# Gate and up products of every expert tile split in two, with load semaphores of their own

## The diff under test

All tiles but the last get what the last had: first the gate product, eight steps of 256 columns, then the up product, eight steps of 256 columns. Each half waits for its own loads. The hidden transpose of the tile before stands between the two, behind the wait for the up weights. SyncE asks for the two gate loads of a slot pair when the gate product has read them (`gate_done`), and for the two up loads when the up product has (`gu_done`); the order of the loads in a tile goes from gate, up, gate, up to gate, gate, up, up.

```diff
-        gu_in = [sem(f"gate_up{s}_loaded") for s in range(SLOTS + 2)]
+        gate_in = [sem(f"gate{s}_loaded") for s in range(SLOTS + 2)]
+        up_in = [sem(f"up{s}_loaded") for s in range(SLOTS + 2)]
+        gate_done = sem("gate_done")
...
+            def gate_weights(s, e, used):
+
+                wait(sp, gate_done, used)
+                sp.dma_start(gu_w[s][:, 0:BLOCK], eg[e]).then_inc(gate_in[s], 16)
+
+            def up_weights(s, e, used):
+                wait(sp, gu_done, used)
+                sp.dma_start(gu_w[s][:, BLOCK:], eu[e]).then_inc(up_in[s], 16)
+
             def gate_and_up(s, e, used):
-
-                wait(sp, gu_done, used)
-                sp.dma_start(gu_w[s][:, 0:BLOCK], eg[e]).then_inc(gu_in[s], 16)
-                sp.dma_start(gu_w[s][:, BLOCK:], eu[e]).then_inc(gu_in[s], 16)
+                gate_weights(s, e, used)
+                up_weights(s, e, used)
...
             for i in range(3, TILES - 1):
-                for h, s in enumerate(slots_of(*tiles[i])[0]):
-                    gate_and_up(s, 2 * i + h, i - 2)
+                for load in (gate_weights, up_weights):
+                    for h, s in enumerate(slots_of(*tiles[i])[0]):
+                        load(s, 2 * i + h, i - 2)
...
-            for h, s in enumerate(last):
-                sp.wait_ge(gu_done, TILES - 3)
-                sp.dma_start(gu_w[s][:, 0:BLOCK], eg[NE - 2 + h]).then_inc(last_gate_in[h], 16)
-            for h, s in enumerate(last):
-                sp.dma_start(gu_w[s][:, BLOCK:], eu[NE - 2 + h]).then_inc(gu_in[s], 32)
-            for h, s in enumerate(last):
-                down_weights(s, NE - 2 + h, TILES - 3)
+            for load in (gate_weights, up_weights, down_weights):
+                for h, s in enumerate(last):
+                    load(s, NE - 2 + h, TILES - 3)
...
-            act.wait_ge(last_gate_done, 1)
+            act.wait_ge(gate_done, TILES)
...
                 wait(pe, hid_done, i - 1)
-                w = []
                 slots, m = slots_of(n, u)
+                w = [gu_w[s].rearrange("p (m k f) -> p m k f", m=2, k=KD) for s in slots]
                 for s in slots:
-                    pe.wait_ge(gu_in[s], m * 32)
-                    w.append(gu_w[s].rearrange("p (m k f) -> p m k f", m=2, k=KD))
-                for k in range(KD):
-                    if k == KD // 2 and between is not None:
-                        between()
-                    for h in range(2):
-                        r = slice(h * ROWS, (h + 1) * ROWS)
-                        ins = pe.matmul(gu[u % 2][r, :], xeT[:, u % 2, k, r], w[h][:, :, k, :],
-                                        start=(k == 0), stop=(k == KD - 1))
-                ins.then_inc(gu_done, 1)
+                    pe.wait_ge(gate_in[s], m * 16)
+                for up in range(2):
+                    if up:
+                        for s in slots:
+                            pe.wait_ge(up_in[s], m * 16)
+                        if between is not None:
+                            between()
+                    for k in range(KD):
+                        for h in range(2):
+                            r = slice(h * ROWS, (h + 1) * ROWS)
+                            ins = pe.matmul(gu[u % 2][r, up * DE:(up + 1) * DE], xeT[:, u % 2, k, r],
+                                            w[h][:, up, k, :], start=(k == 0), stop=(k == KD - 1))
+                    ins.then_inc(gu_done if up else gate_done, 1)
```

More of the change, by code:

```diff
@@ L405, in build @@
         zero_set, rows_zeroed = sem("zero_set"), sem("rows_zeroed")
-        last_gate_done = sem("last_gate_done")
-        last_gate_in = [sem(f"last_gate{h}_loaded") for h in range(2)]
         hot_done, half_done, spread_done, y_sum = sem("last_hot_done"), sem("down_half_done"), sem("last_rows_spread"), \
@@ L519, in weights @@
             def weights(n, u, j):
-                for load in (gate_and_up, down_weights):
+                for load in (gate_weights, up_weights, down_weights):
                     for h, s in enumerate(slots_of(n, u)[0]):
@@ L1831, in _ @@
                 for h, s in enumerate(slots):
-                    pe.wait_ge(gu_in[s] if up else last_gate_in[h], m * 32 if up else 16)
+                    pe.wait_ge(up_in[s] if up else gate_in[s], m * 16)
                 for k in range(KD):
@@ L1838, in _ @@
                                         start=(k == 0), stop=(k == KD - 1))
-                ins.then_inc(gu_done if up else last_gate_done, 1)
+                ins.then_inc(gu_done if up else gate_done, 1)
             turn_hidden(*tiles[-1])
```

## The computation

```python
def hierarchical_moe(x, w_group_router, b_group_router, w_expert_router, b_expert_router,
                     w_gate, w_up, w_down):
    ...                      # top 1 of 4 groups, top 2 of its 8 experts -> combine
    for grp in range(N_GROUPS):
        hid = (jax.nn.silu(jnp.einsum('td,edf->tef', t, w_gate[grp]))
               * jnp.einsum('td,edf->tef', t, w_up[grp]))
        y = y + jnp.einsum('tef,efd->td', hid * combine[:, grp, :, None], w_down[grp])
```

## The kernel as it stood

| what | value |
|---|---|
| time, median of 3 | 665.77 us |
| profiled execution, its own time | 666.67 us |
| its span | 664.9 us |
| expert weights first used | 410.08 us |
| TensorE busy, 410 to 665 us | 213.9 of 255 us |
| VectorE busy, 410 to 665 us | 53.2 of 255 us |
| TensorE waiting for up weights in L1786 | 26.9 us in 8 waits |

### One profiled run, no edit

One profiled execution on the slowest core, in us unless ns is written; L12 is line 12 of the kernel. 1 busy time (PEld: TensorE's weight loads), 2 busy tenths in 40 slices (PEclk: granted clock), 3 DMA queues, 4 the chain that ended last, 5 costly groups with the idle time before them and its releaser, 6 DMA issues.

```text
span 664.9 us, 7128 instructions
## 1 busy us (share of the span) xinstructions
PE 591.0 (89%) x2803; PEld 292.3 (44%) x2803; DVE 222.2 (33%) x544; ACT 121.6 (18%) x289; POOL 71.4 (11%) x87
## 2 busy tenths in 40 slices
PE   3999799999999999999999955999978868697992
PEld 2887247445554554444444642333323323232340
DVE  3649798820112221222202361221211111111117
ACT  2320364001632325100001220011100000000010
POOL 9300000300000000000000001111111111110025
PEclk9999799999999999999999975999999989889897
DMA  9928005891101121130694185699999999999957
GB/s 235 242 80 314 13 4 188 97 172 65 63 26 40 63 64 63 64 113 13 239 424 190 64 317 206 276 410 421 419 419 419 418 420 421 420 421 421 386 199 282
DMA packets 47032, 151.46 MB, mean 228 GB/s; under 512 B 6043, under 2 KB 24011, under 8 KB 34704
## 3 DMA queue, kind: packets, MB, share of 16 engines
q1 hardware_dynamic: 39088, 136.32, 53.2%
q0 software_dynamic: 6272, 11.71, 7.6%
q10 hardware_dynamic: 1632, 2.88, 1.4%
HBM read 142.13 MB, written 16.74 MB: 239 GB/s over the span
## 4 chain that ended last, share of the span: by engine, by line
PE 60%; DMA 14%; DVE 12%; SPq 10%; issue 2%; ACT 1%; POOL 0%; POOLq 0%; ACTq 0%; DVEq 0%
PE bank L1474 30%; PE bank L1786 9%; DMA hT<-in_w_expert_up 9%; PE bank L1711 8%; SPq L512 5%; PE bank L1812 4%; DVE slot L1066 3%; SPq L517 3%; SPq L513 2%; DMA xr<-in_x 2%; DVE slot L1073 2%; DMA slot<-expert_rows 1%; PE bank L1769 1%; PE bank L1642 1%; DMA expert_rows<-gates,early 1%
## 5 line engine op out<-in xcount | busy, mean ns | idle before, releaser
L1474 PE MATMUL bank<-hT,ring 128*128 128x512 f32 x256 | 113.1, 597 | 0.0
L1786 PE MATMUL bank<-slot,gates 128*64 128x512 f32 x240 | 79.9, 649 | 19.4 <-DMA ring<-in_w_expert_up 10.4
L1474 PEld LDWEIGHTS bank<-hT,ring 128*128 128x128 f32 x256 | 47.6, 190 | 57.9 <-issue 57.8
L658 POOL DMA_INDIRECT xs<-normed_rows,early x16 | 16.2, 1016 | 404.2 <-DVE early L1374 277.2
L1409 DVE SCALAR_TENSOR_TENSOR gates<-bank,early,gates 128x256 f32<-128x256 f32 x16 | 7.7, 484 | 147.0 <-ACT gates L899 140.8
L1711 PE MATMUL bank<-ring,gates 128*128 128x512 f32 x128 | 55.6, 592 | 0.0
L1786 PEld LDWEIGHTS bank<-slot,gates 128*64 128x64 f32 x240 | 23.2, 149 | 66.6 <-issue 63.7
L1786 PE MATMUL bank<-free,gates 128*64 128x512 f32 x80 | 40.9, 659 | 8.8 <-DMA hT<-in_w_expert_up 8.8
L1474 PE MATMUL bank<-ring,hT 128*128 128x256 f32 x192 | 43.6, 390 | 1.8 <-DMA ring<-in_w_in 1.8
L1474 PE MATMUL bank<-slot,ring 128*128 128x512 f32 x96 | 42.8, 593 | 0.0
L1786 PE MATMUL bank<-hT,gates 128*64 128x512 f32 x80 | 40.9, 659 | 0.0
(11 more groups left out here) (284 smaller groups left out, 676.7 us busy)
## 6 DMA issues: line engine op xcount, KB each, us to landing
slot<-in_w_expert_gate SPq DMA_DIRECT2D x17, 1024.0 KB, 26.9
slot<-in_w_expert_up SPq DMA_DIRECT2D x17, 1024.0 KB, 26.5
slot<-in_w_expert_down SPq DMA_DIRECT2D x17, 1024.0 KB, 29.0
ring<-in_w_in SPq DMA_DIRECT2D x13, 1024.0 KB, 10.1
ring<-in_w_expert_down SPq DMA_DIRECT2D x10, 1024.0 KB, 27.5
free<-in_w_expert_gate SPq DMA_DIRECT2D x5, 1024.0 KB, 25.5
free<-in_w_expert_up SPq DMA_DIRECT2D x5, 1024.0 KB, 29.3
ring<-in_w_expert_gate SPq DMA_DIRECT2D x5, 1024.0 KB, 27.0
```

Source lines behind the costliest of these rows:

```text
L658: pool.indirect_dma_start(xe[:, u % 2, :], None, hrow, bass.IndirectOffsetOnAxis(at, 0), bounds_check=last_token, oob_is_err=False).then_i ...
L1474: ins = pe.matmul(dst, lhsT, rhs, start=(n == 0), stop=(n == len(pairs) - 1))
L1786: ins = pe.matmul(gu[u % 2][r, :], xeT[:, u % 2, k, r], w[h][:, :, k, :], start=(k == 0), stop=(k == KD - 1))
```

## A guess before measuring

The prediction took the stream of expert weights to bound the expert stage. It summed 4.7 us at the stream's head and 2.5 us at the tail to 7.2 us saved, giving 658.6 us, range 655 to 663.

## Timing with the edit

The edit saved 0.64% of the run time.

The changed kernel takes 662.22 us (median of 6 runs, 660.42 to 663.05), where the kernel before took 665.57 us beside it (median of 6, 664.5 to 667.29). The ratio is 0.9936, 95% interval 0.9919 to 0.9953: faster by 3.35 us in the medians. The forecast was 658.6 us, so 7.2 us faster, with a range of 655 to 663 us. The span of the profiled execution fell from 664.9 to 661.2 us.

What follows compares the result with a forecast made beforehand.

Steps and rivals of the forecast that it cites:

- The limit: Expert stage, from about 410 us: bound by the stream of expert weights, DMA idle 415 to 418 us, then full at 434 GB/s.
- 4.7 us for the head: Start of the weight stream: gate loads asked for at 415.9 us, not 420.6, move the whole stream forward by about 4.7 us.
- 2 to 3 us more at the tail: Tile 14: gate half runs while up weights stream, 4 to 6 us less, of which only 2 to 3 us count.
- Splitting costs nothing: Expert products: 64 products of 256 columns take 7.08 us for a tile, as much as the wide ones.
- The fear of a loss: Row gathers of tiles 2 and 3 slowed, TensorE stalls, result loads queue: 667 us; chances within 0.5% 0.11, slower 0.03.

## Review

### Why the gain came, and only half as large as forecast

**The main cause.** The kernel is faster by 3.35 us (ratio 0.9936, 0.9919 to 0.9953) because loads of gate weights no longer wait for the whole product of the tile whose slots they reuse. Those behind tile 0, the first of the 16 tiles of two experts, are asked for 3.99 us earlier, and the stream of expert weights, which bounds the expert stage, runs 2.8 us ahead from there. With the split products kept and the early requests alone undone, the kernel took 666.49 us against 666.63 us (ratio 0.9988, 0.9973 to 1.0003): nothing measurable is left. How the gain divides among the other parts is less certain:

| kernel | ratio to the kernel before |
|---|---|
| products split, requests not early | 0.9988 (0.9973 to 1.0003) |
| early request behind tile 0 alone | 0.9977 (0.9965 to 0.9990) |
| early request behind tile 0, and tile 14 (the last but one) split | 0.9960 (0.9944 to 0.9976) |
| whole change, two measurements | 0.9936 and 0.9933 |

The first two together come to 0.35%, the whole change to 0.64 and 0.67%. Neighbours in the table overlap in their intervals, so that the parts need each other is likely and not proven.

Two paths run to the end, nearly equally long in the traces: tile 14's rows, scattered to memory and loaded back, and the last tile's own products. The split shortens the first alone; the earlier stream brings both forward. With the split alone the last tile's up weights held the end (its last up product began at 637.63 us, and at 634.02 us in the changed kernel).

**The limit was named rightly.** The forecast said that the weight stream bounds the expert stage and that its head is empty before tile 0's slots come free. It is: in the kernel before the DMA engines moved nothing from 415 to 418 us, and once full they ran at about 420 GB/s, in both kernels, to between 620 and 624 us.

**First step that missed: 4.7 us for the head.** The forecast took the end of tile 0's gate product, 415.9 us, against the old request at 420.6 us, and moved the whole stream by the difference. The request itself came as forecast: counted from the first use of expert weights it went out 5.80 us after instead of 10.54, 4.74 us earlier. In the span it was 3.99 us, because in this trace the expert stage began 0.75 us later than in the other; the eight traces at hand begin it between 410.08 and 411.06 us, so that is the spread of executions. But the bytes moved up to 427 us lead by only 1188 KB, 2.8 us at 420 GB/s, and tile 14's up weights were there 2.8 us earlier, by 610.5 us instead of 613.3. In a second trace of the changed kernel, which began the stage only 0.17 us later than the kernel before, the lead was 1404 KB by 442 us, 3.3 us. So the head was worth about 3 us, not 4.7. The gap in front of the stream was not all free: in it the kernel before moved 276 KB, by far the most of it gathered rows, between 418 and 421 us. That is 0.7 us of the stream's rate, and it is now done inside the stream. The rest of the difference lies in windows of 371 to 406 GB/s, below the stream's usual 420.

**Second step that missed: 2 to 3 us more at the tail.** The forecast saw that the gate half of tile 14's product could run while its up weights still streamed, 4 to 6 us less on top of the head's 4.7. At this point it was right: the product ends 9.4 us earlier (614.6 us instead of 624.0), 2.8 us from the stream, and the rest because the gate half was done and because TensorE's granted clock stayed at 1.00 of full speed where it had been 0.56 to 0.59 from 612 to 620 us. The forecast then counted only 2.5 us of it, since "the remaining down weights and the last tile's weights still land at the stream's pace". That was the right objection, taken too lightly. The last tile's up weights landed at 633.88 us. TensorE had waited for them for 3.15 us, its granted clock was down to 0.69 between 632 and 636 us, and the up product took 5.10 us where the gate product before it took 3.67 us. Of the 9.4 us the start of TensorE's last step, the spreading of the last tile's rows to tokens, kept 1.07. In the span the whole gain is 3.7 us, so 0.9 us beside the head's 2.8. The kernel before hid this landing behind the product of tile 14, which ran late and long.

That the end of the stream is the new limit is shown by a run: with the last tile's 2 MB of up weights left out the kernel took 658.72 us, ratio 0.9872 (0.9854 to 0.9891), about 4 us less than with them. That run also frees the DMA engines for tile 14's result rows, so it does not say how much of the 4 us is TensorE's wait. The clock's part looks smaller. With TensorE kept busy in the wait, the up product took 3.67 us and the kernel 661.17 us, ratio 0.9918 (0.9900 to 0.9936); against 0.9936 that is about 1 us, with overlapping intervals. The Trainium skill describes this under "TensorE: Matmul & The Clock Gate", section "HAM oscillation — how this bites in real kernels": a wait for data slows the clock, so the work behind the wait starts slow. The trace agrees in this place, with 5.10 us against 3.67. It did not happen every time: in the kernel with only tiles 0 and 14 split, the same product came after a wait of 3.13 us and took 3.67 us.

**"Splitting costs nothing" held.** The first 32 products of tile 0 with 256 columns took 5.76 us in the changed kernel, and the 16 of 512 columns had taken 5.82 us.

**The fear of a loss did not come true.** The forecast's way to no gain was that the earlier loads slow the row gathers of the early tiles until TensorE stalls. The gathers inside the fuller stream stopped nothing: TensorE was busy in every one of the windows from 415 to 427 us.

**What the tiles in between do, and what is left open.** With tiles 1 to 13 whole, the earlier start of the stream opens a second hole in it: the loads behind tile 1 are asked for only at 427.61 us (early request alone) or 428.13 us (with tile 14 split, too), and from 427 to 430 us the engines move 265 and 232 GB/s where the changed kernel, which asks at 424.77 us, moves 418. In the second of these traces the stream's lead by 442 us is 1.6 us, against 3.3 us for the whole change beside it. This is a likely reason why the early request alone gave less than the stream was moved, and for the last 0.9 us of the whole change; that it is the reason was not tested by a run, and the trace of the early request alone, its fastest execution, kept a lead of 3.0 us in spite of the hole.

### What to carry to other kernels

When a stage is bound by a stream of loads, only the holes in the stream and what follows its last landings can move the end. Moving the first request forward lets the queue run dry sooner, so check that the next requests come early enough, too; once the engines stay full, asking earlier changes nothing. Count a bubble at the head as free only after taking off what already uses it. A path shortened at the tail is worth no more than its lead over the second path: look up when the last loads land before crediting it, because an engine that catches up with the stream starts to wait, and may then run slower behind the wait.

### What the runs showed of the hardware

The stream does not end at full rate. Windows of the changed kernel, columns as before:

```profile
620.00:624.00 4.00, 3.13 (x17) 1.14 (x15) 0.69 (x1) 0.87 (x2) 0.97 (x1) 1.00 0.93 389
624.00:628.00 4.00, 2.71 (x18) 1.22 (x16) 0.69 (x1) 0.60 (x1) 0.58 (x1) 1.00 0.85 354
628.00:632.00 4.00, 2.87 (x28) 1.94 (x24) 0.00 (x0) 0.38 (x1) 0.38 (x1) 1.00 0.70 282
632.00:636.00 4.00, 1.98 (x10) 1.37 (x12) 0.00 (x0) 0.00 (x0) 0.00 (x0) 0.69 0.33 138
```

All weight requests were out by 613.2 us, and yet the engines' share falls step by step from 0.93 to 0.33 over 16 us. The 4.65 MB moved in these windows would have taken 11.1 us at 420 GB/s and took up to 16. The kernel before shows the same fall (0.91, 0.74, 0.50, 0.39 from 624 to 640 us). It looks as if some of the 16 DMA engines still have their part of the last loads when others have finished; the rows show only their mean. The Trainium skill, "DMA: Bandwidth & Descriptors", section "Why a DMA increments its semaphore by 16 and not by 1", says that each engine in use adds one as its own data lands, so that a load counts as landed with its last engine. No run here shows the single engines. The last up load needed 31.4 us from request to landing, while the medians of the 1 MB up loads in the page after are 25.5 to 29.4 us.
